# A reordered step list for the recurrent heads of a two-layer hybrid block on eight cores

## The chip, the cores and the metric

One Trainium2 chip, all 8 cores of it. Each core computes one of the 8 batch elements with the same program, and nothing is exchanged between cores. The metric is the device time of the slowest core, in microseconds. On a core, TensorE multiplies, VectorE and ScalarE read and write SBUF and PSUM, GpSimd works on SBUF and issues the loads that change type on the way (weights from f32 to bf16), and SyncE issues the other transfers.

## The reference

Two layers over latent tokens x (8 x 2048 x 1024), with a context of 256 tokens that passes through the first layer's projections. The even layer has four heads of differential softmax attention and four recurrent heads; the odd layer has a gated MLP over chunks and a short gated convolution. Each layer normalizes its input, shifts and scales it with adaptive vectors, projects, mixes, projects back and adds with a gate:

```python
def adaln(cond, w, b):
    m = jnp.matmul(jax.nn.silu(cond), w) + b
    return jnp.split(m, 3, axis=-1)
```

The adaptive vectors hang on c alone (3 x 1024 columns per layer), so those that are used late can be computed anywhere before. The recurrent heads (`hgrn2_scan`) run forward and backward over the tokens with a state of 128 x 128 per head. Per chunk of 64 tokens, with G the running sum of log f:

```python
        A = jnp.einsum('bhtk,bhsk,bhtsk->bhts', qb, kb, decay)
        o = jnp.einsum('bhts,bhsv->bhtv', A, vb) + jnp.einsum('bhtk,bhkv->bhtv', qb * jnp.exp(G), S)
        S_new = jnp.exp(G_last[:, :, 0, :])[..., None] * S + jnp.einsum('bhsk,bhsv->bhkv', kb * jnp.exp(G_last - G), vb)
```

The two directions are added, and each output row is divided by its root mean square over the head.

## The kernel before

The program of a core has these stages, one behind the other on every engine: adaptive vectors that are needed at once, projections of attention, attention, recurrent heads, output projection with the odd layer's gated MLP, convolution. The change touches the recurrent heads, about 540 to 860 us of the profiled execution.

There the work is cut into 20 *pairs*, five per head. A pair is one block of 512 tokens for the forward direction and one for the backward direction (pair 0 of each head is the context's 256 tokens for both). The order of all engines is written out by hand: a loop over steps s = -2 to 21, and in each step the list of names that `HGRN_STEP` (line 598) gives for the engine. `step_events` (line 627) turns a name into the pair, head or block that it has in step s; a name may have nothing to do in a step. Each engine runs its list strictly in order, and semaphores tie the engines together. In step s the names stand for:

- `f_ahead`, `f_last` (TensorE, line 793): projections of the forget gates of pair s + 2, in PSUM banks 0 and 1. `f` (ScalarE, line 887), `ln` (934), `exp` (939), `lf` (947): the gate functions of pair s + 1.
- `scan` (VectorE, line 1073): running sums of pair s. `M` (ScalarE, lines 957 and 961): exponentials at the middles of the chunks; it waits for the scan. `sub` (GpSimd, 1109): subtracts the middle; it waits for `M`. `E` (ScalarE, 898 and 902): the decays; they wait for `sub`. `kg` (GpSimd, 1117): the key products, decayed keys of pair s. `qg` (VectorE, 1051): the same for queries.
- `T` (TensorE, line 810): transposes of the keys of pair s - 1 into PSUM bank 1; `T` of ScalarE (924) copies them to SBUF. `A` (TensorE 821, VectorE 1018): scores of pair s - 1 inside a tile of 128 tokens.
- `U0`, `U1`: the two groups of state updates of pair s - 1. TensorE (line 841) makes the products, VectorE (1038) steps the state, GpSimd (1135) writes the state at the chunk's middle (`Smid`). The last update of a group on VectorE waits until GpSimd has written `Smid` of the group before, since the state's slots are used in turn. Pair 0 of a head has no `U1`, and the last update of a head is left out.
- `O` (TensorE, lines 854 and 860): outputs of two blocks, in steps 6, 7, 11, 12, 16, 17, 20 and 21. Line 860 waits for `Smid`. `O` of ScalarE (986) squares them. `X` and `Y` are then the sums of squares (TensorE 879) and the normalization (ScalarE 992 and 994), and `fin` the product (VectorE 1078, GpSimd 1123). In steps without outputs `X` and `Y` can be projections of queries (TensorE 801, ScalarE 973).
- `ada`: adaptive vectors for later, computed in 16 pieces of 256 columns, two each in steps 3, 4, 5, 8, 9, 10, 13 and 14 (`ADA_STEPS`, line 572). TensorE (line 868) waits for the piece's weights and makes 16 products of one column each; ScalarE copies two columns. The weights have two buffers, `wa2`. `ada` of GpSimd waits until TensorE is through with piece n and issues the load of piece n + 2 into the same buffer:

```python
        elif what == "ada" and a + 2 < len(ADA_STEPS):
            u = of["ada", a, 0]
            w.wait_ge(s["full%d" % u.bank], u.full)
            load_later(k, a + 2)
```

- `load` (GpSimd): in steps 3 and 8 the load of the projection weights of the head after next (`wB`, line 741), in step 18 that of the odd layer (`wC`, line 1174).

All loads that GpSimd issues go through one software queue. The banks that a name takes are fixed by `HgrnUses` (line 678) from TensorE's list: outputs take 6 and 7, adaptive pieces 6 and 7, transposes 1, and the sums of squares 0 and 1 in turn. In the loop of `act_hgrn` (line 905) each branch waits for what it reads; `M` begins with

```python
            w.wait_ge(s["G"], 2 * (a + 1))
```

Of the kernel before, what the change touches and what calls it, by code (L numbers as in the profile page):

```python
# [590 lines left out]
def pair_groups(p):  # L591
# [4 lines left out]
V_STEP = (-2, -2, -1, -1, -1, 0, 0, 0, 0, 0, 1, 1, 1, 1, 1, 2, 2, 2)  # L596

HGRN_STEP = {
# [3 lines left out]
    "pool": ("sub", "kg", "U0", "load", "ada", "U1", "fin"),  # L602
}


# [1263 lines left out]
```

## Time and profile before

| | |
|---|---|
| Time, median of 3 runs | 1217.31 us (1216.61 to 1219.17) |
| Profiled execution, its own time | 1217.24 us |
| Its span, on the slowest core (core 3) | 1216.2 us |
| Spans of the 8 cores | 1201.8 to 1216.2 us |
| TensorE busy | 1012.5 us (83%) |
| VectorE, ScalarE, GpSimd busy | 640.9, 661.7, 478.7 us |
| Mean granted clock of TensorE, core 3 | 0.918 |
| Adaptive loads of the recurrent heads | 16 of 512 KB |

The span is what the profiler sees between the first and the last instruction of the slowest core, and the time beside it is that of the same execution. In the page's 40 slices TensorE is busy at 9 tenths nearly throughout, but only at 4 to 7 tenths in slices 18 to 27, and these are the recurrent heads. Where it says L868 the line of the kernel is meant; a name such as `arena<-ada_w` is the tile written and the tensor read. Nearly all tiles of SBUF are named arena, so lines tell them apart.

### The profile page before, as it was taken

How to read it: one execution, taken by the hardware profiler on the slowest of the kernel's cores; microseconds unless marked ns; L12 is line 12 of the kernel's file. 1: busy time of each engine (PE TensorE's matmuls, PEld its weight loads, DVE VectorE, ACT ScalarE, POOL GpSimd, SP SyncE). 2: the span in 40 equal slices, each digit the busy share in tenths (PEclk: the TensorE clock that was granted, in tenths of full speed). 3: DMA queues.
4: the chain of work that ended last, by engine and by line, in shares of the span. 5: the costliest groups of instructions: out<-in, count | busy, mean ns of one | idle time of the engine just before them, and what ended most of it. 6: DMA issues, size and time to landing. Idle time of an engine off the chain costs nothing.

```text
span 1216.2 us, 21657 instructions; the slowest of 8 cores (1201.8 to 1216.2 us)
## 1 busy us (share of the span) xinstructions
PE 1012.5 (83%) x7453; PEld 530.7 (44%) x7453; DVE 640.9 (53%) x1379; ACT 661.7 (54%) x967; POOL 478.7 (39%) x475
## 2 busy tenths in 40 slices
PE   1589998999999999997457466764599997899998
PEld 0244554565555555444234234333244443344443
DVE  3359886334433443146438438578466665255343
ACT  1046666999999998454339348583244443222200
POOL 2269995111101111113547548475345554122100
PEclk9799999999999999999677676886799998899999
DMA  9971210700010000200450541109733334320167
GB/s 200 167 145 53 70 35 1 122 2 1 2 16 1 2 1 2 35 1 1 61 70 1 77 55 17 38 1 223 228 104 105 104 105 121 70 70 19 70 214 270
DMA packets 44797, 87.64 MB, mean 72 GB/s; under 512 B 4848, under 2 KB 29584, under 8 KB 43536
## 3 DMA queue, kind: packets, MB, share of 16 engines
q0 software_dynamic: 26544, 29.36, 16.5%
q1 hardware_dynamic: 18144, 56.89, 14.8%
q8 instruction: 61, 1.00, 0.3%
q14 instruction: 48, 0.39, 0.1%
HBM read 98.81 MB, written 16.79 MB: 95 GB/s over the span
## 4 chain that ended last, share of the span: by engine, by line
PE 64%; DMA 9%; DVE 9%; issue 6%; POOL 6%; ACT 5%; another core or an unknown queue 0%; DVEq 0%; ACTq 0%; POOLq 0%; SPq 0%
PE psum L464 13%; PE psum L1435 9%; DMA arena<-ada_w 8%; PE psum L428 7%; PE psum L1270 6%; PE psum L1444 5%; PE psum L801 3%; PE psum L773 3%; PE psum L275 2%; PE psum L783 2%; PE psum L793 2%; PE psum L272 2%; PE psum L286 2%; PE psum L280 2%; DVE arena L1374 2%
## 5 line engine op out<-in xcount | busy, mean ns | idle before, releaser
L479 ACT ACTIVATE arena<-psum 128x1024 bf16<-128x1024 f32 x288 | 265.9, 1103 | 7.9 <-PE psum L464 7.9
L464 PE MATMUL psum<-arena 128*128 128x129 bf16 x2304 | 183.0, 221 | 8.2 <-DVE arena L499 6.0
L464 PEld LDWEIGHTS psum<-arena 128*128 128x128 bf16 x2304 | 130.8, 98 | 76.5 <-issue 61.5
L428 PE MATMUL psum<-arena 64*128 64x512 bf16 x576 | 112.1, 387 | 2.8 <-ACT arena L479 1.6
L1038 DVE SCALAR_TENSOR_TENSOR arena<-arena,psum 128x128 f32<-128x128 f32 x272 | 74.5, 340 | 73.4 <-PE psum L841 67.2
L1435 PE MATMUL psum<-arena 128*128 128x512 bf16 x512 | 112.6, 383 | 0.0
L552 POOL TENSOR_TENSOR arena<-arena 128x4 f32<-128x4 f32 x16 | 16.1, 1008 | 216.9 <-DVE arena L521 216.9
L793 PE MATMUL psum<-arena 128*128 128x512 bf16 (+1 forms) x320 | 77.3, 393 | 14.5 <-ACT arena L992 12.0
L1270 PE MATMUL psum<-arena 128*128 128x512 bf16 x384 | 87.6, 385 | 0.0
L1117 POOL TENSOR_TENSOR arena<-arena 128x512 bf16<-128x512 f32 (+1 forms) x40 | 45.7, 1164 | 81.7 <-ACT arena L898 81.7
L1435 PEld LDWEIGHTS psum<-arena 128*128 128x128 bf16 x512 | 50.6, 99 | 61.6 <-issue 2.5
L1135 POOL TENSOR_TENSOR arena<-arena 128x512 bf16<-128x512 f32 x64 | 73.7, 1176 | 9.6 <-DVE arena L1038 9.5
L1243 PE MATMUL psum<-arena 128*128 128x512 bf16 x256 | 60.9, 394 | 8.1 <-POOL arena L1123 8.1
L1073 DVE TENSOR_TENSOR_SCAN arena<-arena 128x512 f32<-128x512 f32 (+1 forms) x40 | 64.5, 1653 | 0.3
L1530 POOL TENSOR_TENSOR arena<-arena 128x512 bf16<-128x512 f32 x16 | 26.1, 1630 | 92.8 <-DVE arena L1502 92.8
L1109 POOL TENSOR_TENSOR arena<-arena 128x256 f32<-128x256 f32 (+3 forms) x40 | 22.4, 580 | 91.3 <-ACT arena L957 91.3
L377 POOL TENSOR_TENSOR arena<-arena 128x1024 bf16<-128x1024 f32 x18 | 42.4, 2355 | 38.3 <-DVE arena L327 38.2
L1270 PEld LDWEIGHTS psum<-arena 128*128 128x128 bf16 x384 | 37.5, 99 | 43.1 <-issue 2.8
L1444 PE MATMUL psum<-arena 128*128 128x512 bf16 x256 | 55.4, 379 | 0.0
L499 DVE COPY arena<-psum 128x390 f32<-128x390 f32 (+1 forms) x48 | 21.9, 512 | 62.8 <-PE psum L464 62.8
L389 POOL TENSOR_TENSOR arena<-arena 128x16 f32<-128x16 f32 (+1 forms) x18 | 49.8, 2768 | 13.0 <-DVE arena L344 12.9
L793 PEld LDWEIGHTS psum<-arena 128*128 128x128 bf16 x320 | 32.0, 106 | 52.4 <-issue 26.1
(182 smaller groups left out, 1835.0 us busy)
## 6 DMA issues: line engine op xcount, KB each, us to landing
arena<-x SPq DMA_DIRECT2D x32, 512.0 KB, 4.6
out<-arena SPq DMA_DIRECT2D x32, 512.0 KB, 4.4
arena<-ada_w POOLq DMA_DIRECT2D x16, 512.0 KB, 7.5
arena<-out SPq DMA_DIRECT2D x16, 512.0 KB, 5.2
arena<-ada_w POOLq DMA_DIRECT2D x4, 1024.0 KB, 31.8
arena<-even_w_A POOLq DMA_DIRECT2D x4, 1024.0 KB, 56.6
arena<-even_w_out SPq DMA_DIRECT2D x8, 512.0 KB, 7.1
arena<-odd_w_D POOLq DMA_DIRECT2D x4, 1024.0 KB, 9.8
```

The lines of the kernel that those rows point to most:

```text
L389: pool.tensor_tensor(out=k.qrs[t % 2][:, lo:16], in0=k.qss[t % 2][:, lo:16], in1=k.mh[:, lo:16], op=ALU.pow).then_inc(s["qrs"], 1)
L428: mm = pe.matmul(k.bank(3 + 2 * (g % 2) + m), lhsT=k.qkT[rows, 4 + b // 4, j * 128:(j + 1) * 128], rhs=k.qkT[rows, b // 4, q0:q0 + 512], s ...
L464: mm = pe.matmul(acc_of(k, m, t)[:, 0:129], lhsT=k.Et[g % 3][:, m * 512 + t * 128:m * 512 + (t + 1) * 128], rhs=k.vaug[:, j, b // 4, 0:129 ...
L479: e = act.activation(out=k.Et[g % 3], in_=k.psum[:, 3 + 2 * (g % 2):5 + 2 * (g % 2), :].rearrange("p b n -> p (b n)"), func=AF.Exp)
L793: mm = pe.matmul(k.bank(u.bank)[:, 0:nt], lhsT=k.wB[h % 2][:, 1 + i, c, :], rhs=k.hT[:, c, t0:t0 + nt], start=(c == 0), stop=(c == 7))
L1038: dve.scalar_tensor_tensor(out=k.Vin[d][:, cn % 8, :], in0=k.Vin[d][:, c % 8, :], scalar=m_of(k, a, d, c), in1=pu, op0=ALU.mult, op1=ALU.a ...
L1073: dve.tensor_tensor_scan(out=H, data0=k.smask[:, 0:nt], data1=H, initial=first, op0=ALU.mult, op1=ALU.add).then_inc(s["G"], 1)
L1135: pool.tensor_tensor(out=k.Smid[d][:, c0 - 4:c0, :], in0=k.Vin[d][:, c0 % 8:c0 % 8 + 4, :], in1=m_of(k, a, d, c0, 4).unsqueeze(2).to_broad ...
L1243: mm = pe.matmul(k.bank(u.bank), lhsT=k.yT[:, c, t * 128:(t + 1) * 128], rhs=k.o_wo[c][:, n * 512:(n + 1) * 512], start=(c == 0), stop=(c ...
L1270: mm = pe.matmul(k.bank(u.bank), lhsT=k.h1[:, c, i * 128:(i + 1) * 128], rhs=k.wC[:, g, c, :], start=(c == 0), stop=(c == 7))
L1435: mm = pe.matmul(k.bank(u.bank), lhsT=k.wD[j][:, g, c, :], rhs=k.h1[:, c, b * 512:(b + 1) * 512], start=(c == 0), stop=(c == 7))
L1444: mm = pe.matmul(k.bank(u.bank), lhsT=k.yT[:, c, i * 128:(i + 1) * 128], rhs=k.o_wo[c][:, n * 512:(n + 1) * 512], start=(c == 0), stop=(c ...
```

## The change

On TensorE the transposes come ahead of the outputs. On ScalarE the transposes' copy and the middles' exponentials come ahead of the squares. On GpSimd the adaptive loads come right behind the key products, ahead of the first group's middle states and of the loads of projection weights. No instruction is added, removed or changed; every buffer and bank stays.

```diff
--- before.py
+++ after.py
@@ -596,10 +596,10 @@
 V_STEP = (-2, -2, -1, -1, -1, 0, 0, 0, 0, 0, 1, 1, 1, 1, 1, 2, 2, 2)
 
 HGRN_STEP = {
-    "pe": ("O", "T", "A", "ada", "mods", "X", "U0", "Y", "f_ahead", "U1", "f_last", "v"),
-    "act": ("f", "ln", "O", "T", "M", "X", "exp", "E", "ada", "mods", "Y", "lf"),
+    "pe": ("T", "O", "A", "ada", "mods", "X", "U0", "Y", "f_ahead", "U1", "f_last", "v"),
+    "act": ("f", "ln", "T", "M", "O", "X", "exp", "E", "ada", "mods", "Y", "lf"),
     "dve": ("mods", "scan", "A", "U0", "qg", "U1", "fin", "v", "wo"),
-    "pool": ("sub", "kg", "U0", "load", "ada", "U1", "fin"),
+    "pool": ("sub", "kg", "ada", "U0", "load", "U1", "fin"),
 }
```

## Rows read from the trace of the kernel before

**Rows 1.** The page, chain that ended last, by line.
```profile
PE psum L464 13%; PE psum L1435 9%; DMA arena<-ada_w 8%; PE psum L428 7%; PE psum L1270 6%; PE psum L1444 5%; PE psum L801 3%; PE psum L773 3%; PE psum L275 2%; PE psum L783 2%; PE psum L793 2%; PE psum L272 2%; PE psum L286 2%; PE psum L280 2%; DVE arena L1374 2%
```

**Rows 2.** Waits, 535 to 860 us: engine line <- releaser: us, times, longest.
```profile
PE psum L868 <- DMA arena<-ada_w: 46.6, 10, 11.5
...
ACT arena L957 <- DVE arena L1073: 24.6, 12, 4.6
```

**Rows 3.** Time line of TensorE (start, us, line, xcount [idle]); last: a window's busy times, PEclk.
```profile
582.22 1.06 PE L821 MATMUL psum<-arena 128*128 128x128 bf16 x8
...
597.44 0.56 PE L868 MATMUL psum<-arena 128*128 128x1 bf16 x16 [2.08 <-DMA arena<-ada_w]
...
597.87 3.57 PE L801 MATMUL psum<-arena 128*128 128x512 bf16 x8
...
618.03 0.56 PE L868 MATMUL psum<-arena 128*128 128x1 bf16 x16 [2.26 <-DMA arena<-ada_w]
...
683.96 0.57 PE L868 MATMUL psum<-arena 128*128 128x1 bf16 x16 [2.09 <-DMA arena<-ada_w]
...
703.54 0.56 PE L868 MATMUL psum<-arena 128*128 128x1 bf16 x16 [2.10 <-DMA arena<-ada_w]
...
597.40:601.40 4.00, 3.96 (x26) 1.50 (x28) 0.00 (x0) 0.00 (x0) 0.00 (x0) 0.50 0.00 0
```

**Rows 4.** Time line of GpSimd, steps 3, 4, 8 and 9.
```profile
579.94 2.04 POOL L1135 TENSOR_TENSOR arena<-arena 128x512 bf16<-128x512 f32 x2
...
581.92 0.63 POOL L741 DMA_DIRECT2D arena<-even_w_B  x1
...
582.55 1.78 POOL L116 DMA_DIRECT2D arena<-ada_w  x2
...
608.00 1.82 POOL L116 DMA_DIRECT2D arena<-ada_w  x2
...
670.38 1.77 POOL L116 DMA_DIRECT2D arena<-ada_w  x2
...
694.53 1.82 POOL L116 DMA_DIRECT2D arena<-ada_w  x2
```

**Rows 5.** Time lines of VectorE and ScalarE, steps 3 and 4.
```profile
579.66 1.89 DVE L1038 SCALAR_TENSOR_TENSOR arena<-arena,psum 128x128 f32<-128x128 f32 x7
...
582.41 4.07 DVE L1073 TENSOR_TENSOR_SCAN arena<-arena 128x512 f32<-128x512 f32 x2
...
601.59 0.59 ACT L973 COPY arena<-psum 128x512 f32<-128x512 f32 x1 [14.39 <-PE psum L801]
```

**Rows 6.** Time lines of VectorE, GpSimd and TensorE, scans alone, steps 5 and 6.
```profile
572.52 2.45 DVE L1073 TENSOR_TENSOR_SCAN arena<-arena 128x512 f32<-128x512 f32 x2
...
628.08 4.01 DVE L1073 TENSOR_TENSOR_SCAN arena<-arena 128x512 f32<-128x512 f32 x2
...
629.54 3.38 POOL L1135 TENSOR_TENSOR arena<-arena 128x512 bf16<-128x512 f32 x2
...
633.06 1.01 PE L860 MATMUL psum<-arena 128*128 128x64 bf16 x16 [4.54 <-POOL arena L1135]
...
635.59 0.61 PE L810 MATMUL psum<-arena 128*128 128x128 bf16 x4
```

**Rows 7.** Time lines of VectorE, ScalarE and TensorE, step 7.
```profile
645.07 3.60 DVE L1073 TENSOR_TENSOR_SCAN arena<-arena 128x512 f32<-128x512 f32 x2
...
647.62 1.07 ACT L986 ACTIVATE arena<-psum 128x512 f32<-128x512 f32 x2
...
648.58 1.02 ACT L924 COPY arena<-psum 128x1024 bf16<-128x1024 bf16 x1
...
649.47 0.26 ACT L957 ACTIVATE arena<-arena 128x16 f32<-128x16 f32 x1
...
650.02 0.67 ACT L992 ACTIVATE arena<-psum,arena 128x512 f32<-128x512 f32 x1
...
648.45 1.10 PE L879 MATMUL psum<-arena 128*128 128x512 f32 x2 [0.30 <-ACT arena L986]
```

## Prediction

> **What bounds the kernel now.** I read the page's chain of waits first. The loads of adaptive weights (destination `wa2`, line 116) stand in it as a DMA, beside lines where TensorE works [rows 1]. Next came the waits in the stretch of the recurrent heads (535 to 860 us). TensorE stood still 46.6 us in ten waits, all at the adaptive products of line 868 and all for that DMA; nothing else in the stretch holds it as long without work behind it [rows 2]. The second row of that group matters later: ScalarE's exponential of the middles has to wait for VectorE's scan, up to 4.6 us at a time.
>
> Then the time lines. On TensorE, step 4 shows the shape of a stall: the key products end at 583.28, the first adaptive product waits until its weights are in (the 11.5 us of rows 2), the second set starts at 597.44, and the next projection only then [rows 3]. Stalls of this kind are in steps 4, 5, 9, 10 and 14, two waits in each. Steps 8 and 13 have none, as their weights were issued three steps before. On GpSimd one sees why the weights are late [rows 4]: the key products of step 3 end at 579.94, then come two products for the middle states (line 1135, 2.04 us), then the 768 KB load of `wB`, and only at 582.55 the two adaptive loads. GpSimd's own condition, the adaptive product of the same step on TensorE, had been met long before, so the late place alone holds the issue back. While TensorE stands, everything stands: ScalarE's next copy had waited 14.39 us [rows 5].
>
> **The change part by part.** Each moved piece is priced at the queue that it leaves and at the one it now stands ahead of.
>
> 1. *Adaptive loads ahead of U0 and of `load` on GpSimd.* Seven steps issue two loads each (3, 4, 5, 8, 9, 10, 13); five of these are waited for. The sum goes by the second set of products, which ends a stall. In steps 4, 9 and 13 the issue moves by the two products of line 1135, 2.04 us [rows 4], and all else of the transfer stays: 3 x 2.04 = 6.1 us. In steps 3 and 8 it moves by these and by `wB`'s issue, 2.61 us (582.55 less 579.94), and `wB` is no longer in front on GpSimd's queue. With `wB` ahead, issue to second set took 597.44 - 582.55 = 14.89 us and 683.96 - 670.38 = 13.58; without it 618.03 - 608.00 = 10.03 and 703.54 - 694.53 = 9.01 [rows 3, 4], 9.5 in the mean (step 13's is like these). So step 3 gives 2.6 + 5.4 = 8.0 us and step 8 gives 2.6 + 4.1 = 6.7. In all 6.1 + 8.0 + 6.7 = **20.8 us** of the 46.6. `wB` itself lands some 2 us later at worst plus its own turn, for products that come five steps on; that is hidden.
>
> What is queued behind the issue: U0's two products start 1.8 us later (two issues took 1.78 us [rows 4]). VectorE's last state update waits for them, then the scan starts 1.8 us later (it ended at 582.41 + 4.07 = 586.48 [rows 5]), then middles, subtraction, decays. The decays sit behind ScalarE's copy of the projection, which now came at 601.59 and would come 8 us earlier, at about 593.6 [rows 5]. The scan would be over at about 588.3 and subtraction 2 us after. So 3 us of slack are left in step 4, and the stall hides it at no cost; if the stall were gone altogether, 1.8 us would appear in each of the five steps.
>
> In steps 5 and 10 the last group has no such update to wait for, and the scan starts at once (628.08). Before, GpSimd issued loads under it until 629.54 and had U0 behind it already; U1's products end at 632.92 and TensorE's outputs wait for exactly that (4.54 us, 633.06) [rows 6]. Now one more product of U0 falls under a scan. A pair of scans takes 2.45 us alone and 4.01 beside GpSimd; a pair of these products takes 2.04 alone and 3.38 beside a scan [rows 4, 6]. The total of GpSimd's work is the same; if product and scan take turns, one more product is stretched by half of the difference, 0.7 us; if both were slowed in proportion throughout, 1.5 us. Nearest to the row is the first: +0.7 twice, **+1.4 us**. The Trainium skill (SBUF — State Buffer, Who interferes with whom) has an instruction of VectorE with two inputs in SBUF and one of GpSimd exclude each other for the whole instruction, which makes it 0.7; slowing in proportion would make the sum 1.6 us worse. The 4.01 us of the pair of scans against 2.45 alone [rows 6] agree with either.
>
> 2. *Transposes ahead of the outputs, on TensorE and ScalarE.* This acts only in steps that have outputs (6, 7, 11, 12, 16, 17, 20, 21; in 21 there is no transpose). In steps 6 and 11 the transposes drop into the wait of 4.54 us. Behind the outputs they were four, a piece of 0.61 us by a modelled end [rows 6]; the sum of squares that follows starts earlier by 0 to 0.6, I take 0.4: **-0.8 us**. In step 16 GpSimd is done sooner and ScalarE may then wait for the scan; between -0.4 and +0.2, taken as nothing. In step 20 what follows is a weight load that VectorE waits for, so a gain on TensorE isn't seen: nothing.
>
> 3. *Steps 7, 12 and 17: squares behind copy and middles.* Here ScalarE is busy without a gap: squares at 647.62, copy 648.58, middles 649.47, normalization 650.02 [rows 7]. The sum of squares on TensorE (1.10 us) ran under copy and middles. Afterwards: copy from 647.62 (its transposes need bank 1, which ScalarE frees ahead of `ln`), middles wait for the scan (645.07 + 3.60 = 648.67) and run at 648.7, squares start 0.55 later at 649.25, the first ends at 649.85, TensorE's sum takes 1.10, so normalization starts at 651.0 in place of 650.02. This cover is lost, with no other work in its place: +1.0 us three times, **+3.1 us** with the semaphores. Bounds: 0 (if the next block were not set by ScalarE) and 2.0 each, if TensorE ran this at its lower clock.
>
> Sum: -20.8 + 1.4 - 0.8 + 3.1 = **-17.1 us**. The profiled execution took 1217.24 us (span 1216.2), 0.07 below the median of the runs, so 1217.24 - 17.1 = 1200.1 us.
>
> Unpriced is the clock. After the stall the first projection ran at a granted clock of 0.50, the lower of TensorE's two levels (1.2 of 2.4 GHz), for 3.57 us [rows 3]. Shorter stalls may leave it at the upper one, 1.8 us per stall at most. Every remaining stall is still 4 us or longer, so I take 0 and keep -1.8 (step 10 alone) as likely bound.
>
> **Rivals.** *A, the order of issue doesn't set the landing*: `wB`'s data still shares the engines with the two loads, as it is issued 4 us after the first of them, ahead of the 9.5 us it takes both to arrive. Then 5.4 + 4.1 of part 1 are lost: 1209.6 us. For it speaks that 9.0 to 10.0 us are more than the 4 us head start; against it, that all are on one software queue. The Trainium skill (DMA: Bandwidth & Descriptors, Two DMAs through the same engine are not ordered) has descriptors of one queue start in order, which is against A; the 4.1 to 5.4 us that the loads lost behind `wB` [rows 3, 4] agree. A half of it would be 1204.9.
>
> *B, GpSimd can't write descriptors in the new place*: the issue now stands beside state updates of VectorE (1.89 us for seven [rows 5]), not beside scans. If each issue had to wait for them, the 2 us of five steps were gone: 1210. Against it: beside scans, which do hold GpSimd's products, two issues took the same 1.8 us [rows 4, 6]. The Trainium skill (SBUF — State Buffer, SBUF: two separate sides) has GpSimd unable to write descriptors while VectorE copies in a two-port mode, which would give B's time if these updates counted as such; no row here shows an issue that was held.
>
> *C, slower: squares behind the scan.* ScalarE's middles now stand between outputs and squares and wait for the scan. If in the six steps it came late by the longest wait of rows 2, 4.6 us, that is 27.6 us more: 1227.7. It decides from (20.8 - 1.4 + 0.8 - 3.1) / 6 = 2.9 us of lateness per step. Against it: in step 7 the scan ended at 648.67, 0.2 us before it would be needed, and in step 6 before the outputs.
>
> *D, nothing happens*: another engine is ready only when the weights are (no change, 1217.3). Against it: copies on ScalarE and updates on VectorE waited for TensorE right behind the stall.
>
> *E, more than forecast*: clock and lost cover turn out well, 1190 to 1194.
>
> **How the numbers follow.** Forecast 0.74 (1194 to 1206), A in whole or half 0.12, B 0.03, E 0.05, C 0.03, D 0.03. The forecast's own range: landings of 9.0 to 10.0 us move it by 1, part 3 by 3, scans by 1.6, the clock by -1.8 and, less likely, -5. To hold the time 8 times in 10 the range takes in half of A and part of its whole: 1194 to 1208. A measurement can tell 0.2% (2.4 us) from no change. Faster by more: 0.74 + 0.12 + 0.03 + 0.05 = 0.94, less 0.01 for mixtures, 0.93; within 0.2%: 0.04; slower: 0.03.
>
> **What would show it.** Waits for the adaptive loads on line 868 in sum 24 to 28 us, the longest under 5 (from 11.5); issues right behind line 1117; step 3's second set 9 to 10 us after its issue, not 14; `wB`'s issue after U0. Outputs after step 5 wait as long or 0.7 more, with the transposes (line 810) in that gap. In step 7 ScalarE idle 0.7 us or so between squares (986) and normalization (992), which was none. Wrong I am if the wait sum stays over 35 us, if line 957 holds the squares, or if the saved time reappears as a wait of line 1109 or 898 right behind a stall.

## The result and the profile after

The changed kernel takes 1206.62 us in the median of 4 runs (1205.33 to 1207.8), against 1218.24 us for the kernel before (4 runs). The ratio is 0.990, with a 95% interval of 0.9873 to 0.9927: 8.9 to 15.5 us faster. 17.1 us were forecast.

The slowest core of the profiled execution is now core 7 with 1205.0 us, the fastest core 1 with 1189.0. In the chain that ended last, the loads of adaptive weights stand fourth with 7%, where they stood third with 8% [rows 1]. Of that share 41 us before and 40 us now lie at the very start of the program, which the change doesn't touch, so the share says little of the recurrent heads:

```profile
PE psum L464 13%; PE psum L1435 9%; PE psum L428 8%; DMA arena<-ada_w 7%; PE psum L1270 6%; PE psum L1444 3%; PE psum L773 3%; PE psum L801 2%; PE psum L783 2%; PE psum L272 2%; PE psum L275 2%; DVE arena L1073 2%; PE psum L286 2%; DVE arena L1374 2%; PE psum L280 2%
```

The waits of core 7 in the recurrent heads (us in total, times, longest):

```profile
ACT arena L957 <- DVE arena L1073: 41.5, 16, 4.6
PE psum L868 <- DMA arena<-ada_w: 32.3, 10, 5.2
...
PE psum L841 <- DVE arena L1038: 25.4, 8, 6.9
...
ACT arena L992 <- PE psum L879: 7.6, 8, 1.8
```

and the one of core 3, on which the prediction was made:

```profile
PE psum L868 <- DMA arena<-ada_w: 23.4, 10, 2.7
```

Beside [rows 2], TensorE's wait for the weights fell from 46.6 us to 23.4 on core 3, but only from 40.9 to 32.3 on core 7. On the eight cores it was 40.9 to 46.8 us before and is now 23.1 to 24.2 on four (1, 3, 4, 6) and 29.0 to 32.3 on the other four. The four long ones set the time. ScalarE's wait for the scan (line 957) rose by 15 us in the mean of the cores; 7 of these come with the loads alone (`e1_loads_only` below), where they cost little.

The time lines of GpSimd and TensorE on core 7 in steps 3 and 4 answer to [rows 3, 4]:

```profile
577.09 2.51 POOL L1117 TENSOR_TENSOR arena<-arena 128x512 bf16<-128x512 f32 x2 [0.82 <-ACT arena L898]
579.54 1.83 POOL L116 DMA_DIRECT2D arena<-ada_w  x2
581.38 2.05 POOL L1135 TENSOR_TENSOR arena<-arena 128x512 bf16<-128x512 f32 x2
583.36 0.62 POOL L741 DMA_DIRECT2D arena<-even_w_B  x1
...
588.07 0.56 PE L868 MATMUL psum<-arena 128*128 128x1 bf16 x16 [5.18 <-DMA arena<-ada_w]
591.87 0.57 PE L868 MATMUL psum<-arena 128*128 128x1 bf16 x16 [3.23 <-DMA arena<-ada_w]
592.29 3.57 PE L801 MATMUL psum<-arena 128*128 128x512 bf16 x8
```

and the same of core 3:

```profile
576.51 1.84 POOL L116 DMA_DIRECT2D arena<-ada_w  x2
...
582.60 0.56 PE L868 MATMUL psum<-arena 128*128 128x1 bf16 x16 [2.74 <-DMA arena<-ada_w]
585.89 0.56 PE L868 MATMUL psum<-arena 128*128 128x1 bf16 x16 [2.72 <-DMA arena<-ada_w]
```

The loads go out right behind the key products on both. From issue to second set it takes 585.89 - 576.51 = 9.4 us on core 3, as priced (9.5), and 591.87 - 579.54 = 12.3 us on core 7. Nothing on core 7's own queue is different.

**A table by step.** The time of the heads can be cut at the first state product of each step (the first of line 841, U0). The interval of step s is then from its U0 to that of step s + 1, the last one up to the first output projection (line 1243). The table gives sums of intervals in us, as a mean over the eight cores of the profiled execution. In the last three runs some cores were disturbed, so only the cores named are taken, and one of the four runs of before behind the ratios of `e5` to `e8` took 1235 us against 1217 to 1221, which makes these ratios 0.3% too low and their intervals wide. What a step does ahead of its U0 lies in the interval before: the outputs of step 7 are in interval 6, the stall of step 4 in interval 3.

| intervals | 3, 8 | 4, 9, 13 | 5-7, 10-12, 15-17 | others | all |
|---|---|---|---|---|---|
| what lies in them | stalls behind `wB` | other stalls | outputs | | |
| before | 52.7 | 59.5 | 114.5 | 92.9 | 319.5 |
| after | 41.6 | 53.8 | 118.7 | 94.2 | 308.3 |
| e1_loads_only | 41.8 | 54.6 | 115.2 | 94.5 | 306.1 |
| e2_order_only | 53.4 | 60.6 | 119.0 | 94.9 | 327.8 |
| e3_wb_later | 40.2 | 53.9 | 120.6 | 95.0 | 309.8 |
| e4_squares_before_middles | 41.9 | 54.9 | 117.0 | 95.4 | 309.2 |
| e5_wb_in_front | 48.3 | 54.3 | 118.2 | 91.9 | 312.7 |
| e6_ada_before_kg | 34.5 | 42.8 | 114.5 | 94.1 | 285.9 |
| e7_best | 34.1 | 42.6 | 111.7 | 96.3 | 284.8 |
| e8_scalar_back | 42.1 | 54.0 | 118.7 | 95.8 | 310.6 |
| e9_ada_before_kg_old_order (cores 4, 5) | 37.0 | 40.7 | 112.1 | 93.1 | 283.0 |
| e10_tensor_back (cores 0 to 3, 6, 7) | 41.0 | 54.6 | 122.1 | 93.2 | 310.9 |
| e11_ada_first (cores 6, 7) | 30.1 | 39.2 | 112.3 | 95.6 | 277.2 |

So the change gave 11.1 us in intervals 3 and 8 (14.7 forecast), 5.6 in 4, 9 and 13 (6.1), took 4.2 around the outputs (3.7), and 1.3 elsewhere (0 forecast). Interval 2, which nothing in the change touches, moves by itself between 14.0 and 15.7 us from core to core, and interval 20 between 18.4 and 21.9 in these two kernels; the column of the others says little below 2 us. The sum around the outputs differs between the cores too, by up to 6 us before and 4 after.

**The steps with outputs.** VectorE, GpSimd, TensorE and ScalarE of core 7 in steps 5 and 6, beside [rows 6]:

```profile
620.10 5.51 DVE L1073 TENSOR_TENSOR_SCAN arena<-arena 128x512 f32<-128x512 f32 x2
...
619.56 4.97 POOL L1135 TENSOR_TENSOR arena<-arena 128x512 bf16<-128x512 f32 x4
...
620.93 0.38 PE L810 MATMUL psum<-arena 128*128 128x128 bf16 x4 [0.84 <-ACT arena L887]
621.17 0.61 PE L854 MATMUL psum<-arena 128*128 128x128 bf16 x8
624.68 1.01 PE L860 MATMUL psum<-arena 128*128 128x64 bf16 x16 [2.90 <-POOL arena L1135]
...
625.71 0.23 ACT L957 ACTIVATE arena<-arena 128x16 f32<-128x16 f32 x1 [3.23 <-DVE arena L1073]
```

Nearly all of the four products of line 1135 now falls under the two scans. GpSimd loses nothing by it (4.97 us for four, against 2.04 + 3.38 in [rows 4, 6]), and the outputs start 0.4 us sooner after the key products than before, not 0.7 later. VectorE pays: its scans take 5.51 us in place of 4.01, and the middles on ScalarE wait for them until 625.71, when the first outputs are done, with the squares behind them.

Step 7 on ScalarE and TensorE, beside [rows 7]; the first row is from step 6, the projection that closes it:

```profile
633.99 3.25 PE L793 MATMUL psum<-arena 128*128 128x512 bf16 x8 [2.42 <-ACT arena L992]
638.07 0.61 PE L810 MATMUL psum<-arena 128*128 128x128 bf16 x8 [0.84 <-ACT arena L887]
...
641.30 1.10 PE L879 MATMUL psum<-arena 128*128 128x512 f32 x2 [0.35 <-ACT arena L986]
...
639.05 1.00 ACT L924 COPY arena<-psum 128x1024 bf16<-128x1024 bf16 x1
639.95 0.24 ACT L957 ACTIVATE arena<-arena 128x16 f32<-128x16 f32 x1
...
640.47 1.06 ACT L986 ACTIVATE arena<-psum 128x512 f32<-128x512 f32 x2
642.50 0.69 ACT L992 ACTIVATE arena<-psum,arena 128x512 f32<-128x512 f32 x1 [0.96 <-PE psum L879]
```

Here is the idle time forecast: 0.96 us before the normalization, which had none. From copy to normalization it is now 3.45 us; from the squares of before, which stood first, it was 650.02 - 647.62 = 2.40. That is +1.05, as worked out. Not foreseen is the first row: the projection took 3.25 us where others took 1.89. TensorE had stood 2.42 us before it, and its last 1.7 us ran at a granted clock of 0.50. The wait alone doesn't decide this, as the same 2.42 us stand before projections of 1.89 us on other cores.

### The profile page after: what moved, and what is told of

The parts are those of the page before. It is cut to its first block, busy times and chain, and to the rows that moved or that the text cites. A ratio compares the mean times of both kernels' runs of the same rounds, so it can differ in the third digit from the quotient of the medians.

```text
span 1205.0 us, 21653 instructions; the slowest of 8 cores (1189.0 to 1205.0 us)
## 1 busy us (share of the span) xinstructions
PE 1008.3 (84%) x7453; PEld 527.5 (44%) x7453; DVE 642.7 (53%) x1379; ACT 661.5 (55%) x967; POOL 480.3 (40%) x475
## 4 chain that ended last, share of the span: by engine, by line
PE 63%; DMA 11%; DVE 10%; issue 6%; POOL 5%; ACT 5%; another core or an unknown queue 0%; DVEq 0%; ACTq 0%; POOLq 0%; SPq 0%
PE psum L464 13%; PE psum L1435 9%; PE psum L428 8%; DMA arena<-ada_w 7%; PE psum L1270 6%; PE psum L1444 3%; PE psum L773 3%; PE psum L801 2%; PE psum L783 2%; PE psum L272 2%; PE psum L275 2%; DVE arena L1073 2%; PE psum L286 2%; DVE arena L1374 2%; PE psum L280 2%
## 5 line engine op out<-in xcount | busy, mean ns | idle before, releaser
L464 PEld LDWEIGHTS psum<-arena 128*128 128x128 bf16 x2304 | 131.7, 98 | 77.0 <-issue 62.0
L428 PE MATMUL psum<-arena 64*128 64x512 bf16 x576 | 112.6, 388 | 2.0 <-DVE arena L351 1.2
L1435 PE MATMUL psum<-arena 128*128 128x512 bf16 x512 | 112.6, 383 | 0.0
L793 PE MATMUL psum<-arena 128*128 128x512 bf16 (+1 forms) x320 | 76.6, 390 | 15.4 <-ACT arena L992 12.8
L1435 PEld LDWEIGHTS psum<-arena 128*128 128x128 bf16 x512 | 50.6, 99 | 61.6 <-issue 2.5
L1530 POOL TENSOR_TENSOR arena<-arena 128x512 bf16<-128x512 f32 x16 | 25.8, 1610 | 93.2 <-DVE arena L1502 93.2
L1270 PEld LDWEIGHTS psum<-arena 128*128 128x128 bf16 x384 | 37.6, 100 | 43.1 <-issue 2.7
L499 DVE COPY arena<-psum 128x390 f32<-128x390 f32 (+1 forms) x48 | 21.9, 513 | 63.1 <-PE psum L464 63.1
L389 POOL TENSOR_TENSOR arena<-arena 128x16 f32<-128x16 f32 (+1 forms) x18 | 50.0, 2776 | 13.8 <-DVE arena L344 13.8
L527 DVE COPY arena<-psum 128x512 bf16<-128x512 bf16 x16 | 6.8, 425 | 91.0 <-PE psum L439 91.0
```

The source lines that it names most:

```text
L389: pool.tensor_tensor(out=k.qrs[t % 2][:, lo:16], in0=k.qss[t % 2][:, lo:16], in1=k.mh[:, lo:16], op=ALU.pow).then_inc(s["qrs"], 1)
L428: mm = pe.matmul(k.bank(3 + 2 * (g % 2) + m), lhsT=k.qkT[rows, 4 + b // 4, j * 128:(j + 1) * 128], rhs=k.qkT[rows, b // 4, q0:q0 + 512], s ...
L464: mm = pe.matmul(acc_of(k, m, t)[:, 0:129], lhsT=k.Et[g % 3][:, m * 512 + t * 128:m * 512 + (t + 1) * 128], rhs=k.vaug[:, j, b // 4, 0:129 ...
L793: mm = pe.matmul(k.bank(u.bank)[:, 0:nt], lhsT=k.wB[h % 2][:, 1 + i, c, :], rhs=k.hT[:, c, t0:t0 + nt], start=(c == 0), stop=(c == 7))
L1270: mm = pe.matmul(k.bank(u.bank), lhsT=k.h1[:, c, i * 128:(i + 1) * 128], rhs=k.wC[:, g, c, :], start=(c == 0), stop=(c == 7))
L1435: mm = pe.matmul(k.bank(u.bank), lhsT=k.wD[j][:, g, c, :], rhs=k.h1[:, c, b * 512:(b + 1) * 512], start=(c == 0), stop=(c == 7))
```

## Experiments

**The two halves alone.** `e1_loads_only` has TensorE's and ScalarE's lists of before:

```diff
-    "pe": ("T", "O", "A", "ada", ...
-    "act": ("f", "ln", "T", "M", "O", "X", ...
+    "pe": ("O", "T", "A", "ada", ...
+    "act": ("f", "ln", "O", "T", "M", "X", ...
```

> Only GpSimd's list is changed; TensorE's and ScalarE's are those of before. Theory: the change consists of a gain by the loads (steps 3, 4, 8, 9 and 13) and a loss by the new order around the outputs (steps 6, 7, 11, 12, 16, 17: 4.5 us in sum by the intervals from one U0 to the next). Then this alone is faster than the full change, 15 to 17 us below before (ratio 0.986 to 0.988), and the intervals of steps 6 to 7, 11 to 12 and 16 to 17 are as before within 0.5 us. Rival: the loss there comes from the loads' new place (scans and GpSimd's products slow each other after steps 5 and 10); then this gives the change's own 0.990, and intervals 6 and 11 are 1.5 us longer here too.

The ratio to before is 0.9899 (0.9846 to 0.9952), a smaller gain than the 0.986 to 0.988 expected and with an interval too wide to part it from the full change. The table does better: around the outputs it takes 115.2 us, 0.7 more than before and 3.5 less than the full change; the stalls are as in the full change. Interval 6 is 13.1 us (12.8 before, 14.5 after), interval 11 is 12.7 (12.5, 14.0). The rival, that the loads' new place makes this loss, falls.

`e2_order_only` is the opposite, GpSimd's list of before:

```diff
-    "pool": ("sub", "kg", "ada", "U0", "load", "U1", "fin"),
+    "pool": ("sub", "kg", "U0", "load", "ada", "U1", "fin"),
```

> Only TensorE's and ScalarE's lists are changed; the loads stay where they were before. Theory: slower than before by 3 to 5 us (ratio 1.0025 to 1.004), of it about 1.0 us in each of steps 7, 12 and 17, where ScalarE waits for the sum of squares. Rival: the transposes in the wait of the outputs pay for it, and the ratio is 1.000 or less.

1.0026 (1.0010 to 1.0043), slower by 1 to 5 us, and 4.5 us more around the outputs. The new order of TensorE and ScalarE is a loss by itself, as expected. ScalarE's normalization in it waits for the sums of squares 6.5 us, where the profiled core of before waited 3.3; the first of these rows is of `e2_order_only`:

```profile
ACT arena L992 <- PE psum L879: 6.5, 8, 1.6
```

of before:

```profile
ACT arena L992 <- PE psum L879: 3.3, 5, 1.2
```

**Which of the two orders.** `e8_scalar_back` keeps TensorE's new order and takes ScalarE's of before; `e10_tensor_back` is the reverse; `e4_squares_before_middles` leaves only the copy ahead of the squares:

```diff
 # e8_scalar_back
-    "act": ("f", "ln", "T", "M", "O", "X", ...
+    "act": ("f", "ln", "O", "T", "M", "X", ...
 # e10_tensor_back
-    "pe": ("T", "O", "A", "ada", ...
+    "pe": ("O", "T", "A", "ada", ...
 # e4_squares_before_middles
-    "act": ("f", "ln", "T", "M", "O", "X", ...
+    "act": ("f", "ln", "T", "O", "M", "X", ...
```

> The full change, but ScalarE's list is that of before (squares, copy, middles); TensorE's transposes still stand ahead of the outputs. If the loss in steps 7, 12 and 17 is the cover lost on ScalarE, as the prediction has it, the copy and the middles run under the sum of squares again and the intervals 6, 11 and 16 fall by 0.7 to 1.0 us to 13.0 to 13.4. If it is TensorE's own order (the outputs stand behind transposes that wait 0.84 us for a PSUM bank), they stay at 14.0 us or more and ScalarE waits for line 860 instead.

> The full change, but TensorE's list is that of before (outputs, then transposes), while ScalarE still has copy and middles ahead of the squares. If TensorE's order alone costs the 1.3 to 1.8 us of the intervals 6, 11 and 16, they fall to 12.5 to 13.2 us. If either order is enough (on ScalarE the lost cover, on TensorE the later outputs), they stay at 13.5 us or more here too, since ScalarE's copy then waits for transposes that stand behind the outputs, and the squares behind the copy.

> The full change, but on ScalarE the squares come ahead of the middles' exponentials (transposes' copy still first). Theory: the middles (0.55 us) run under the sum of squares again and no longer hold the squares back until the scan ends; 0.5 to 0.9 us less in each of six steps, 2.5 to 4 us in all against the full change (ratio to before 0.987 to 0.988), and ScalarE's wait for the scan (line 957 for 1073) falls by 5 us or more. Rival: only the place of the copy matters (1.0 us of cover); then the ratio stays at 0.990 within 0.001.

`e8_scalar_back` (0.9853, 0.9750 to 0.9956) has 118.7 us around the outputs, just what the full change has; intervals 6, 11 and 16 are 14.1, 14.3 and 14.2. So giving ScalarE its cover back gives nothing back. (The ratio is low for the reason given at the table; the heads took 310.6 us, no less than in the full change.) TensorE and ScalarE of core 1 in its step 7:

```profile
637.74 0.61 PE L810 MATMUL psum<-arena 128*128 128x128 bf16 x8 [1.21 <-ACT arena L887]
638.19 0.61 PE L854 MATMUL psum<-arena 128*128 128x128 bf16 x8
...
639.41 0.60 ACT L986 ACTIVATE arena<-psum 128x512 f32<-128x512 f32 x1 [0.59 <-PE psum L860]
640.33 0.60 ACT L986 ACTIVATE arena<-psum 128x512 f32<-128x512 f32 x1 [0.32 <-PE psum L860]
```

The transposes wait 1.21 us until ScalarE has emptied bank 1, the outputs stand behind them, and ScalarE waits 0.59 and 0.32 us for the outputs. Before the change the outputs came first, and TensorE didn't stand ahead of them in this step on any core.

`e10_tensor_back` (0.9919, 0.9891 to 0.9947) is worst, 122.1 us. ScalarE and TensorE of core 3, step 6:

```profile
624.60 0.59 ACT L924 COPY arena<-psum 128x512 bf16<-128x512 bf16 x1 [5.25 <-PE psum L810]
...
626.44 2.05 PE L879 MATMUL psum<-arena 128*128 128x512 f32 x2 [2.04 <-ACT arena L986]
```

With TensorE's order of before, ScalarE waits 5.25 us for transposes behind the outputs, its squares come behind that, and TensorE in turn waits 2.04 us for the squares. This is where most of the loss is: intervals 5, 10 and 15 took 17.3, 16.6 and 14.8 us, against 14.7, 14.8 and 12.7 in the full change. Intervals 6, 11 and 16, which the expectation was about, took 13.5, 13.4 and 13.4 us. That is between its two cases, at the edge of the second, and above the 12.8, 12.5 and 12.2 of before. So either order is enough for a loss: 114.5 and 115.2 us with both old, 118.7 with TensorE's alone new, 122.1 with ScalarE's alone new, and 118.7 with both. `e4_squares_before_middles` (0.9875, 0.9845 to 0.9904) gets 1.7 us back around the outputs (117.0). Single cores lie between 112.6 and 120.5, so the sum alone doesn't show it; the gain is in intervals 5, 10 and 15 (-1.1, -0.6, -0.5), where the squares had stood behind the middles' wait for a scan, and 6, 11 and 16 gave nothing. ScalarE's wait for the scan fell to 32.5 us on its slowest core. The 2.5 to 4 us expected were too many.

**What `wB` in front costs.** `e5_wb_in_front`:

```diff
-    "pool": ("sub", "kg", "ada", "U0", "load", "U1", "fin"),
+    "pool": ("sub", "kg", "load", "ada", "U0", "U1", "fin"),
```

> The full change, but in steps 3 and 8 wB's load is issued ahead of the adaptive loads again (both still ahead of U0). If wB in front on the queue is what cost 5.4 and 4.1 us before, the second set comes 13 to 15 us after its issue in step 3 and 12 to 14 in step 8 on all cores, the intervals 3 and 8 (U0 to U0) grow from 21.0 and 20.6 us to 24 to 25, and the ratio to before is 0.995 to 0.997. If only the place of the issue counts, they grow by 0.6 us each and the ratio stays at 0.990 to 0.992.

GpSimd and TensorE of core 5 in steps 3 and 4:

```profile
577.75 0.63 POOL L741 DMA_DIRECT2D arena<-even_w_B  x1
578.37 1.78 POOL L116 DMA_DIRECT2D arena<-ada_w  x2
...
590.33 0.56 PE L868 MATMUL psum<-arena 128*128 128x1 bf16 x16 [9.23 <-DMA arena<-ada_w]
592.97 0.57 PE L868 MATMUL psum<-arena 128*128 128x1 bf16 x16 [2.09 <-DMA arena<-ada_w]
```

14.6 us from issue to second set. Over the cores it is 12.8 to 15.4 us in step 3 (mean 14.0) and 11.7 to 13.8 in step 8 (12.7), as before the change, and intervals 3 and 8 are 24.5 and 23.8 us, 3.5 and 3.2 more than in the full change. So `wB`'s place in front is worth 6.7 us of the 11.1, with 0.6 each for its issue. The rest, 2.1 and 2.3 us, is the place ahead of U0, the same as in steps 4 and 9. The ratio, 0.9897 with an interval of 0.9816 to 0.9978, holds both values expected, so it is the table that decides. The Trainium skill (DMA: Bandwidth & Descriptors, Two DMAs through the same engine are not ordered) has descriptors of one queue start in order, and this run agrees: the order of issue on the queue alone made 3.0 us in step 3 (14.0 for 11.0 us in the mean) and 2.6 in step 8 (12.7 for 10.1).

**Why four cores wait longer.** `e3_wb_later` takes `wB`'s load to steps 5 and 10:

```diff
-            if a in (3, 8):
+            if a in (5, 10):
                 for d in range(2):
-                    u = of["f", a + 1, d]
+                    u = of["f", a - 1, d]
                     w.wait_ge(s["full%d" % u.bank], u.full)
-                load_wB(k, a // 5 + 2)
+                load_wB(k, a // 5 + 1)
```

> The full change, with the loads of wB moved from steps 3 and 8 to steps 5 and 10. Theory: in the changed kernel half of the cores wait 29 to 32 us for the adaptive loads and half 23 to 24, because a core that runs behind its neighbour (0 and 1, 2 and 3, 4 and 5, 6 and 7) has its loads in flight while the neighbour loads wB. Then here all cores wait 23 to 25 us, the second set comes 9 to 10 us after its issue in step 3 on all of them, and the slowest core gains 3 to 5 us against the full change, less 1.2 us for wB's issue in front of the outputs: ratio to before 0.986 to 0.989. Rival: the late landings come from the neighbour's adaptive loads themselves, which both cores issue at about the same time; then half of the cores still wait 29 us or more, and the ratio is 0.990 to 0.992.

In step 8 the long landings are gone: 8.7 to 9.6 us on all cores, where the full change had 8.8 to 9.3 on four and 10.2 to 12.1 on the others. Core 7 there, in the full change:

```profile
668.72 0.56 PE L868 MATMUL psum<-arena 128*128 128x1 bf16 x16 [5.10 <-DMA arena<-ada_w]
672.23 0.57 PE L868 MATMUL psum<-arena 128*128 128x1 bf16 x16 [2.95 <-DMA arena<-ada_w]
```

and with `wB` later:

```profile
667.83 0.54 PE L868 MATMUL psum<-arena 128*128 128x1 bf16 x16 [2.75 <-DMA arena<-ada_w]
671.33 0.57 PE L868 MATMUL psum<-arena 128*128 128x1 bf16 x16 [2.96 <-DMA arena<-ada_w]
```

In step 3 only some of it went: 10.8 to 12.0 us on cores 0, 2, 4 and 7, after 12.3 to 13.2 on four cores. So `wB` loads did hold the adaptive loads back, though they were issued behind them, and something else does in step 3. In the mean of the cores the second set came 0.8 us sooner after its issue in both steps (10.2 for 11.0 us, 9.4 for 10.1). That it is the neighbour's transfer fits the full change, where just one core of each pair was long, but not `e1_loads_only`, where both cores 2 and 3 were (12.0 and 12.3 us). It wasn't shown; nor was what remains in step 3. As a whole it gained nothing (0.9893, 0.9867 to 0.9920): `wB`'s issue now stands in front of the products that the outputs wait for, and intervals 5 and 10 grew by 1.4 and 1.1 us.

**Loads further ahead.** GpSimd could issue them as soon as TensorE is through with the last piece. Four orders were tried; the first on top of the full change, the others with TensorE's and ScalarE's lists of before:

```diff
 # e6_ada_before_kg, e9_ada_before_kg_old_order
+    "pool": ("sub", "ada", "kg", "U0", "load", "U1", "fin"),
 # e7_best
+    "pool": ("sub", "ada", "kg", "U0", "U1", "load", "fin"),
 # e11_ada_first
+    "pool": ("ada", "sub", "kg", "U0", "load", "U1", "fin"),
```

> The full change, but the adaptive loads stand ahead of the key products instead of behind them. Theory (the stall is the time from the issue to the landing, 9 to 12 us, less what TensorE has to do): in steps 4 and 9 GpSimd idles from the adaptive products to the decays, so the loads go out 5 us or more earlier and the stalls of steps 5 and 10 vanish; in steps 3, 8 and 13 they go out 1 to 2.5 us earlier, for key products that come up to 1 us later. The waits of line 868 fall from 23 to 32 us to 8 to 16, and the ratio to before is 0.975 to 0.980. Rival: the key products' delay of 1 us reaches TensorE's transposes and decays of every such step, and eats 5 us of it: 0.983 to 0.987.

> TensorE's and ScalarE's lists of before; GpSimd issues the adaptive loads ahead of the key products and the load of projection weights behind U1. By the runs so far the reordering around the outputs costs 2 to 4 us, so this should be the fastest: ratio to before 0.970 to 0.976. If the reordering is neutral once the loads are out of the way: as the run with the adaptive loads ahead of the key products, within 0.001.

> As e7_best, but the loads of projection weights stand behind U0 again, as in the changed kernel. In e7_best the last interval (step 20's U0 to the first output projection) took 24.1 us against 20 to 21 in the others. If this is the load of wC, issued behind U1 in step 18 and then in the way of the 512 KB loads of even_w_out, it falls back to 20 to 22 us and the recurrent heads take 281 to 283 us in place of 284.8 (mean over the cores). If not, it stays at 24 us.

> As e9_ada_before_kg_old_order, but the adaptive loads stand ahead of the subtraction too. In steps 3 and 13 GpSimd idles for over 1 us between the adaptive products and the middles, so the loads go out 2 to 3 us earlier and the stalls of steps 4 and 14 shrink by as much; in steps 4 and 9 the subtraction now waits for the adaptive products that TensorE makes after its stall, and the decays come up to 1 to 2 us later. Sum: recurrent heads between 2 us shorter and 3 us longer than in e9_ada_before_kg_old_order; if the subtraction's wait were hidden by ScalarE's copy of the projection, 5 us shorter.

`e6_ada_before_kg`: 0.9667 (0.9566 to 0.9767). GpSimd on core 7, steps 3 and 4:

```profile
575.34 1.84 POOL L116 DMA_DIRECT2D arena<-ada_w  x2
577.17 2.53 POOL L1117 TENSOR_TENSOR arena<-arena 128x512 bf16<-128x512 f32 x2
...
587.94 0.96 POOL L116 DMA_DIRECT2D arena<-ada_w  x1
589.83 0.87 POOL L116 DMA_DIRECT2D arena<-ada_w  x1 [0.93 <-PE psum L868]
...
594.83 2.50 POOL L1117 TENSOR_TENSOR arena<-arena 128x512 bf16<-128x512 f32 x2 [4.12 <-ACT arena L898]
```

In step 4 the loads go out 7 us before the key products, in GpSimd's idle time, and the stalls of steps 5 and 10 fall to 0.5 to 2.5 us or vanish (waits of line 868 in all steps 5.7 to 14.6 us a core). It is more than the 0.975 to 0.980 expected, also without the 0.3% of the comparison: the key products' delay didn't reach the end.

`e7_best`: 0.9653 (0.9554 to 0.9753). Around the outputs it takes 111.7 us against 114.5, which is 2.8 us less, near the 3.5 that the new order costs above. But its last interval is 24.1 us long. `wC`'s load, now behind U1, fits this: VectorE waits longer for `even_w_out` at the end of the heads, 8.6 to 10.2 us at the longest over the cores, where it was 5.2 to 7.8 in the changed kernel. Core 1, its slowest, waits from 800 us on:

```profile
DVE arena L1082 <- DMA arena<-even_w_out: 10.5, 2, 9.9
```

`e9_ada_before_kg_old_order` puts it back, and the interval is 20.8 us and the longest wait 6.1 to 8.5 (0.9675, 0.9630 to 0.9720, heads 283.0 us on its two cores of the table).

`e11_ada_first`: 0.9626 (0.9590 to 0.9662), the fastest of all, 46 us below before by this ratio and faster than the changed kernel. Core 7, GpSimd and TensorE, steps 3 to 5:

```profile
572.17 1.84 POOL L116 DMA_DIRECT2D arena<-ada_w  x2 [5.51 <-PE psum L868]
...
582.88 0.96 POOL L116 DMA_DIRECT2D arena<-ada_w  x1
584.41 0.87 POOL L116 DMA_DIRECT2D arena<-ada_w  x1 [0.57 <-PE psum L868]
...
583.29 0.57 PE L868 MATMUL psum<-arena 128*128 128x1 bf16 x16 [1.27 <-DMA arena<-ada_w]
583.72 3.57 PE L801 MATMUL psum<-arena 128*128 128x512 bf16 x8
...
596.03 0.54 PE L868 MATMUL psum<-arena 128*128 128x1 bf16 x16
...
597.16 1.89 PE L801 MATMUL psum<-arena 128*128 128x512 bf16 x8
```

The issue waits for TensorE's product and for nothing else. The stall is 1.27 us in step 4 and none in step 5. Behind it the projection of step 5 runs at full rate, 1.89 us for 3.57; that of step 4 still takes 3.57, though the stall before it is down from 11.5 us to 1.3. The subtraction's wait in steps 4 and 9 cost nothing that can be seen (intervals 4 and 9: 11.7 and 11.4 us, after 12.7 and 11.7 in `e9_ada_before_kg_old_order`); the best of the three cases expected holds.

## Why the prediction was right or wrong

The time, 1206.62 us, lies in the range of 1194 to 1208, near its upper end, but the gain is 11.6 us where 17.1 were forecast.

*What bounds the heads* was read rightly: the stalls at line 868. In `e11_ada_first`, which leaves 1 to 5 us of the 41 to 47, the heads are 42 us shorter. So the stalls were paid nearly in full by the kernel's time; not all of the 42 is waiting, as two projections also ran at the upper clock, for 1.7 us each. (What the prediction calls the key products of TensorE, ending at 583.28, are the scores, line 821.)

*Part 1, steps 4, 9 and 13.* 6.1 us forecast, 5.6 measured; intervals 4 and 9 gave 2.0 and 2.1, as worked out, interval 13 gave 1.5.

*Part 1, steps 3 and 8: the term that was mis-sized.* 14.7 us forecast, 11.1 measured. Both causes lie in taking a price from one core. The time with `wB` in front was read off core 3, 14.89 and 13.58 us; over all eight cores it was 13.95 and 13.08 in the mean, 1.4 us less. And the time without it, 9.5 us, came true on four cores alone; the mean was 11.0 and 10.1 us, 2.1 us more. Together 3.5 of the 3.6 missing. Rival A, that `wB` still shares the engines though it is issued later, was given 0.12. By `e3_wb_later` some 1.6 of its 9.5 us came true, 0.8 in each step; what held the loads of step 3 beyond that stays open. Its half, 1204.9 us, is nearer to the 1206.6 measured than the forecast, but by luck: `wB`'s share was smaller, and the rest of the miss came from elsewhere.

*Part 1, steps 5 and 10.* +1.4 us forecast. Alone (`e1_loads_only`) intervals 5 and 10 took 29.4 us together, after 29.9 before: the loss isn't there. That more products fall under the scans was right, but GpSimd's products, which the outputs wait for, were hardly slowed; VectorE's scans were. The prediction had put the loss on GpSimd, whether the two take turns or slow each other in proportion.

*Part 2.* -0.8 us forecast, not seen: intervals 5 and 10 took 14.7 and 14.8 us with the new order and 14.5 and 14.9 without it.

*Part 3: too small, and the mechanism is only half of it.* +3.1 us forecast in intervals 6, 11 and 16. They grew by 5.0, of it 4.0 on top of the new loads (42.5 us, 38.5 in `e1_loads_only`, 37.5 before). The lost cover was 1.05 us in step 7, as worked out. But the transposes in front wait 0.84 to 1.21 us for bank 1, and the outputs behind them come later for it; the prediction priced the transposes in steps 6 and 11 as a gain, and saw no cost in 7, 12 and 17. `e8_scalar_back` shows that the cover alone was not the cause, since with it the loss stayed. The other 1.0 us goes with the clock. The projection that closes the step before (line 793) takes 1.89 us or, at the lower clock, up to 3.6. It was slower in 11 of the 24 cases (three steps, eight cores) before, in 18 after and in 20 in `e1_loads_only`, and such an interval is 1.1 to 1.2 us longer. Compared at one rate, the new order alone costs 1.2 to 1.4 us an interval: 12.0 became 13.2 us where it is fast, and 13.1 became 14.5 where it is slow. What makes it slow in one case and not in the next wasn't shown.

*The clock behind the stalls* was taken as no gain, with 1.8 us as likely bound. In the changed kernel the projections behind the five stalls still took 3.57 us each on core 3, and 3.2 to 3.6 on core 7, 0.7 us less in all. So it was right to take nothing.

*The other rivals.* B had no part: two issues took 1.83 us beside the state updates, as ever. C, squares behind the scan, is there in intervals 5, 10 and 15, for 2.1 us in all, not 27.6. The sum missed by 5.9 us: 3.6 from `wB`, 0.5 from the other stalls, 0.5 around outputs and 1.3 elsewhere, which is about what those intervals move by themselves. The 0.5 around the outputs is small by luck: the 1.4 of part 1 that never came and the 1.9 missing from part 3 nearly cancel.

## What to carry to other kernels

Put the issue of a load where its condition is met, not where its work belongs: of the 41 to 47 us of stalls the change took 11 net, the order that issues at once took nearly all. Here a load of 768 KB in front on the same queue cost the two behind it 3.0 and 2.6 us, and the same load issued behind them still 0.8. Two engines' lists that hand work back and forth are a pair: ScalarE's new order without TensorE's was the worst of the four combinations, and none with a new order was as good as both old. A transpose moved into a gap pays when its bank is free in that gap, not when the engine is. And a price for a transfer wants all cores' traces, not the slowest core's.

## What the hardware showed that was not expected

A pair of scans on VectorE takes 2.45 us alone, 4.01 beside the issue of loads and then two products of GpSimd, and 5.51 beside four products, while these four took 4.97 us, against 4 x 1.02 alone: most of the delay falls on the scan. From the start of the first to the end of the last (619.56 to 625.61 us on core 7) it is 6.05 us, where the six would take 2.45 + 4.08 = 6.5 one behind the other. The Trainium skill (SBUF — State Buffer, Who interferes with whom) lets whichever of the two starts first keep the other out for the whole instruction; that they hardly overlap agrees with it, though the 0.5 us less than one behind the other is some overlap. Nor does the one that waits get its turn next: the first scan, begun under the first product, took 3.60 us, while the second and third product, begun after it, took 1.05 us each, as if alone.

Whether GpSimd's issue of loads slows a scan too is open. In step 3 of before the first of the pair took 1.89 us beside the end of `wB`'s issue and the two that followed, and so did ten scans like it on the eight cores, where one alone takes 1.25 to 1.28. By the same section only a GpSimd instruction that reads SBUF would be in its way, and `e11_ada_first` agrees with that: on every core one scan in step 3, begun before the issues, stood beside two of them and took 1.26 us. On core 7 the issues are those of 572.17 above, and the pair of scans is

```profile
570.86 2.45 DVE L1073 TENSOR_TENSOR_SCAN arena<-arena 128x512 f32<-128x512 f32 x2
```

So two issues beside a scan don't make the 1.89 us by themselves; what does wasn't shown.

The same pair of 512 KB loads, with the same queue ahead, landed in 9.2 to 9.5 us on four cores and 12.3 to 13.2 on the other four of one execution.
